# Pooling mix of a two-block kernel: fp32 products replaced by three products of parts, one pooled tile at a time

**Trace summary.** The page is one execution under the profiler, slowest core; times in us unless marked ns, Lnnn a source line. Parts: engine busy times, 40 slices in busy tenths (PEclk is TensorE's granted clock), DMA queues, the critical chain, the costliest instruction groups (busy, mean ns, idle before and its releaser), DMA issues.

```text
span 1777.3 us, 21061 instructions
## 1 busy us (share of the span) xinstructions
PE 1739.0 (98%) x8312; PEld 1415.3 (80%) x8312; DVE 1004.7 (57%) x1237; ACT 622.5 (35%) x804; POOL 448.0 (25%) x288
## 2 busy tenths in 40 slices
PE   8999999999999999999999999999999999999997
PEld 6888888887788888887888766777778788788885
DVE  7343326344677777777785665244536367787323
ACT  5110112124556655556611200000023667772002
POOL 4323322333111011010032322222323322214330
PEclk9999999999999999999999999999999999999998
DMA  5122131141000111100522211112113411336112
GB/s 210 36 71 72 48 130 48 48 166 48 25 31 7 36 36 37 36 6 32 202 90 95 83 36 36 48 53 77 61 66 124 143 48 60 119 118 249 48 36 95
DMA packets 40673, 133.69 MB, mean 75 GB/s; under 512 B 5516, under 2 KB 5900, under 8 KB 40320
## 3 DMA queue, kind: packets, MB, share of 16 engines
q1 hardware_dynamic: 40288, 131.83, 20.9%
q10 hardware_dynamic: 288, 0.52, 0.1%
HBM read 100.61 MB, written 31.59 MB: 74 GB/s over the span
## 4 chain that ended last, share of the span: by engine, by line
PE 88%; DVE 8%; ACT 2%; issue 1%; DMA 0%; DVEq 0%; SPq 0%; ACTq 0%
PE pair L790 49%; PE pair L1004 8%; PE pair L1061 5%; PE aux L1034 4%; PE pair L1047 3%; PE aux L1189 2%; PE pair L1296 2%; PE pair L801 1%; PE pair L856 1%; PE aux L790 1%; PE pair L809 1%; DVE stat_b L2016 1%; PE pair L1281 1%; PE pair L1309 1%; PE aux L1309 1%
## 5 line engine op out<-in xcount | busy, mean ns | idle before, releaser
L695 POOL CAST w_hi<-w_raw 128x1024 fp32r<-128x1024 f32 x106 | 116.1, 1095 | 1143.3 <-issue 1134.3
L790 PE MATMUL pair<-op_hi,w_hi 128*128 128x512 f32 x990 | 311.9, 396 | 0.8 <-DVE op_lo L1797 0.8
L790 PE MATMUL pair<-op_lo,w_hi 128*128 128x512 f32 x990 | 305.6, 390 | 0.0
L790 PE MATMUL pair<-op_hi,w_lo 128*128 128x512 f32 x990 | 305.1, 389 | 0.0
L697 POOL TENSOR_TENSOR w_lo<-w_raw,w_hi 128x1024 fp32r<-128x1024 f32 x106 | 267.7, 2525 | 8.5
L790 PEld LDWEIGHTS pair<-op_hi,w_hi 128*128 128x128 f32 x990 | 185.1, 188 | 49.5 <-issue 12.7
L790 PEld LDWEIGHTS pair<-op_lo,w_hi 128*128 128x128 f32 x990 | 186.2, 188 | 39.0
L790 PEld LDWEIGHTS pair<-op_hi,w_lo 128*128 128x128 f32 x990 | 186.1, 188 | 38.9
L1792 DVE TENSOR_TENSOR pt_lo<-pair,pt_hi 128x1024 fp32r<-128x1024 f32 x60 | 73.4, 1224 | 63.5 <-ACT pt_hi L1537 59.9
L1537 ACT ACTIVATE pt_hi<-pair 128x1024 fp32r<-128x1024 f32 x60 | 61.6, 1026 | 122.7 <-issue 84.1
L1004 PE MATMUL pair<-opb_hi,w_hi 128*128 128x512 f32 x256 | 101.1, 395 | 0.6 <-DVEq L86 0.6
(11 more groups left out here) (364 smaller groups left out, 3061.0 us busy)
## 6 DMA issues: line engine op xcount, KB each, us to landing
w_raw<-weight_units SPq DMA_DIRECT2D x106, 512.0 KB, 3.4
xf<-y_dram SPq DMA_DIRECT2D x12, 512.0 KB, 4.7
x_dram<-xa SPq DMA_DIRECT2D x8, 512.0 KB, 5.9
xc<-x_dram SPq DMA_DIRECT2D x8, 512.0 KB, 6.8
x_dram<-xc SPq DMA_DIRECT2D x8, 512.0 KB, 2.9
y_dram<-y_d SPq DMA_DIRECT2D x8, 512.0 KB, 2.7
mz_dram<-y_d SPq DMA_DIRECT2D x8, 512.0 KB, 2.9
bm_b<-bm_dram SPq DMA_DIRECT2D x8, 512.0 KB, 4.7
```

The source lines that it names most:

```text
L695: pool.tensor_copy(w_hi[:, u % 2, :], w_raw[:, u % 3, :]).then_inc(w_hi_done, 1)
L790: mm = pe.matmul(acc[:, cols], w, x[:, kx, cols], start=(first and k == 0 and n == 0), stop=(last and k == KT - 1 and n == 2))
```

**Starting point.**

| what | value |
|---|---|
| median of 3 runs | 1780.28 us (1779.43 to 1780.86) |
| the profiled execution, its own time | 1779.11 us |
| its span | 1777.3 us |
| granted TensorE clock, mean | 0.993 |
| TensorE busy | 1739.0 us (98%) |
| TensorE weight loads busy | 1415.3 us (80%) |
| VectorE busy | 1004.7 us (57%) |
| ScalarE busy | 622.5 us (35%) |
| GpSimd busy | 448.0 us (25%) |
| chain that ended last | TensorE 88%, VectorE 8%, ScalarE 2%; line 790 49%, line 1189 2% |
| pooling mix, line 1189 | 64 matmul records, median 592 ns |

**Computes.**

```python
POOL_WINDOWS = (2, 4, 8, 16)

def pool_mixer(u, pool_w, pool_scale):
    """u: (B,S,D_POOL) -> (B,S,D_POOL)."""
    B, S, _ = u.shape
    ug = u.reshape(B, S, N_POOL_GROUPS, POOL_GROUP_DIM)
    pooled = jnp.stack([window_mean_minus_self(ug[:, :, g], w) for g, w in enumerate(POOL_WINDOWS)], axis=2)
    mixed = jnp.einsum('bsgc,gcd->bsgd', pooled, pool_w).reshape(B, S, D_POOL)
    return mixed * pool_scale
...
        pool_x, pool_z, m_x, m_z = jnp.split(proj, [D_POOL, 2 * D_POOL, 2 * D_POOL + D_MLSTM], axis=-1)
        y_pool = pool_mixer(pool_x, pool_w[l], pool_scale[l]) * jax.nn.silu(pool_z)
        y_m = mlstm_branch(m_x, conv_w[l], conv_b[l], w_q[l], w_k[l], w_v[l], w_gates[l],
                           b_gates[l], mh_norm_w[l], skip_w[l]) * jax.nn.silu(m_z)
```

**Change tried.**

- The averaged row of one tile at a time is split: ScalarE copies the high part, VectorE subtracts the low part (`pool_parts`, which holds one tile, in the place of `pooled`). The average itself goes into the free one of the two `conv_acc` buffers.
- The group's mixing weights are split in the same way, high part by ScalarE, low part by VectorE over the raw weights.
- A `mix` call takes one pooled tile (k) and makes its share of both output tiles, three products each, into two regions of `aux`. It is placed in the middle of the third and the fourth unit of the group (in the first group the first call stands behind the third unit).
- The waits and counts of the semaphores follow: three counts of `mix_done` to a group instead of two.

```diff
--- before.py
+++ after.py
@@ -223,12 +223,17 @@
         c_rows = keep("c_rows", [P, KT, S])
         conv_acc = keep("conv_acc", [P, 2, S + 2 * PAD])
         pool_pad = keep("pool_pad", [P, S + 2 * PAD])
-        pooled = keep("pooled", [P, 2, S])
+        pooled_start = at[0]
+        pool_parts = keep("pool_parts", [P, 2, S], F32R)
         sz_p = keep("sz_p", [P, S])
         y_d_start = at[0]
         y_d = keep("y_d", [P, 2, S])
+        pw_start = at[0]
         pw_sb = keep("pw_sb", [P, 2, 2, MD])
         gate_rows = keep("gate_rows", [16, S])
+        pw_lo = nc.alloc_sbuf_tensor_at("pw_lo", [P, 2, 2, MD], F32R, offset=pw_start)
+        pw_hi = nc.alloc_sbuf_tensor_at("pw_hi", [P, 2, MD], F32R, offset=at[0])
+
 
         at[0] = op_start
         kw_t = keep("kw_t", [P, 2, 2, S])
@@ -341,6 +346,7 @@
         bdt_ready, weff_done, weff_ready = sem("bdt_ready"), sem("weff_done"), sem("weff_ready")
         u_ready, conv_done, c_ready, gate_done, gate_ready, gate_stored = (
             sem("u_ready"), sem("conv_done"), sem("c_ready"), sem("gate_done"), sem("gate_ready"), sem("gate_stored"))
+        pool_hi_ready, pw_split = sem("pool_hi_ready"), sem("pw_split")
         pooled_ready, mix_done, szp_ready = sem("pooled_ready"), sem("mix_done"), sem("szp_ready")
         zp_scaled, mz_scaled = sem("zp_scaled"), sem("mz_scaled")
         pw_loaded = [sem(f"pw_loaded{i}") for i in range(2)]
@@ -372,6 +378,10 @@
         def wait_job(eng, job):
 
             eng.wait_ge(unit_done, last_unit(job) + 1)
+
+        def window_mean(n):
+
+            return conv_acc[:, (n // 2 + 1) % 2, 0:S]
 
         OP0 = {"even": 0, "y1": KT, "odd": 2 * KT, "y2": 3 * KT, "in": 4 * KT, "y3": 5 * KT}
         UNIT0 = {"even": BASE[0], "y1": BASE[1], "odd": BASE[2], "y2": BASE[3], "in": BASE[4], "y3": BASE[5]}
@@ -1171,24 +1181,43 @@
                     norm_stats(2, acc_c, aux[:, 0:S])
                 if t >= 2:
                     gates(t - 2)
+            def mix(g, k):
+
+                pe.wait_ge(pooled_ready, 2 * (2 * g + k + 1))
+                if k == 0:
+                    pe.wait_ge(pw_split, 2 * g + 2)
+                    if g == 0:
+                        pe.wait_ge(gate_ready, 1)
+                    else:
+                        pe.wait_ge(y_made, Y0["y3"] + 2 * g)
+                for m in range(2):
+                    wh = pw_hi[:, k, m * P:(m + 1) * P]
+                    wl = pw_lo[:, g % 2, k, m * P:(m + 1) * P]
+                    for n, (w, part) in enumerate(((wh, 0), (wh, 1), (wl, 0))):
+                        for half in range(2):
+                            cols = slice(half * HALF, (half + 1) * HALF)
+                            mm = pe.matmul(aux[:, m * S + half * HALF:m * S + (half + 1) * HALF], w,
+                                           pool_parts[:, part, cols], start=(k == 0 and n == 0), stop=(k == 1 and n == 2))
+                    if k == 1:
+                        mm.then_inc(mix_done, 1)
+                if k == 0:
+                    mm.then_inc(mix_done, 1)
+
             for g in range(4):
+                def within(i):
+
+                    if g == 0 and i == 2:
+                        return
+                    elif i >= 2:
+                        mix(g, i - 2)
+
                 for i in range(4):
-                    unit(BASE[4] + 8 + 4 * g + i, BASE[4] + 8 + 4 * g + i, op_hi, op_lo, "in")
+                    unit(BASE[4] + 8 + 4 * g + i, BASE[4] + 8 + 4 * g + i, op_hi, op_lo, "in",
+                         between=(lambda i=i: within(i)))
                     if g == 0 and i < 2:
                         gates(KT - 2 + i)
-                    if i >= 2:
-
-                        m = i - 2
-                        pe.wait_ge(pooled_ready, 2 * g + 2)
-                        pe.wait_ge(pw_loaded[g % 2], 16 * (g // 2 + 1))
-                        if 2 * g + m >= 1:
-                            pe.wait_ge(y_made, Y0["y3"] + 2 * g + m)
-                        for half in range(2):
-                            cols = slice(half * HALF, (half + 1) * HALF)
-                            for k in range(2):
-                                mm = pe.matmul(aux[:, cols], pw_sb[:, g % 2, k, m * P:(m + 1) * P],
-                                               pooled[:, k, cols], start=(k == 0), stop=(k == 1))
-                        mm.then_inc(mix_done, 1)
+                    if g == 0 and i == 2:
+                        mix(0, 0)
             for t in range(KT):
                 unit(BASE[4] + 24 + t, BASE[4] + 24 + t, op_hi, op_lo, "in")
                 if t == KT - 3:
@@ -1597,12 +1626,39 @@
 
             for t in range(KT):
                 conv_silu(t)
+            def pool_hi(n):
+
+                act.wait_ge(pooled_ready, 2 * n + 1)
+                if n == 0:
+                    act.wait_ge(x_stored, 32 * KT)
+                else:
+                    act.wait_ge(mix_done, 3 * (n // 2) + n % 2)
+                link(act.activation(pool_parts[:, 0, :], window_mean(n), ACT.Copy), pool_hi_ready)
+
+            def pool_weights_hi(g):
+
+                act.wait_ge(pw_loaded[g % 2], 16 * (g // 2 + 1))
+                if g == 0:
+                    act.wait_ge(r_stored, 16)
+                else:
+                    act.wait_ge(mix_done, 3 * g)
+                link(act.activation(pw_hi[:, :, :].rearrange("p a b -> p (a b)"),
+                                    pw_sb[:, g % 2, :, :].rearrange("p a b -> p (a b)"), ACT.Copy))
+                signal(pw_split)
+
+            pool_hi(0)
+            pool_weights_hi(0)
             act.wait_ge(gate_done, 1)
             act.wait_ge(consts_d, 80)
             act.wait_ge(r_stored, 16)
             link(act.activation(gate_rows[:, :], aux[0:16, 2 * HALF:4 * HALF], ACT.Identity,
                                  bias=gb_sb[:, :]), gate_ready)
             for n in range(KT):
+                if n % 2 == 0:
+                    if n:
+                        pool_hi(n)
+                        pool_weights_hi(n // 2)
+                    pool_hi(n + 1)
                 act.wait_ge(zp_scaled, n + 1)
                 link(act.activation(sz_p[:, :], sz_p[:, :], ACT.Silu), szp_ready)
             def reversed_row(row):
@@ -2161,25 +2217,31 @@
                         link(dve.tensor_tensor(total[:, 0:left], total[:, 0:left], edge_sb[:, g, 0, 0:left], ALU.mult))
                     link(dve.tensor_tensor(total[:, S - right:S], total[:, S - right:S],
                                          edge_sb[:, g, 1, PAD - right:PAD], ALU.mult))
-                    if g >= 1:
-                        dve.wait_ge(mix_done, 2 * g)
-                    link(dve.scalar_tensor_tensor(out=pooled[:, i, :], in0=total, scalar=1.0 / w,
+                    link(dve.scalar_tensor_tensor(out=window_mean(n), in0=total, scalar=1.0 / w,
                                            in1=pool_pad[:, PAD:PAD + S], op0=ALU.mult,
                                            op1=ALU.subtract), pooled_ready)
+                    dve.wait_ge(pool_hi_ready, n + 1)
+                    link(dve.tensor_tensor(pool_parts[:, 1, :], window_mean(n), pool_parts[:, 0, :],
+                                           ALU.subtract), pooled_ready)
+                    if i == 0:
+                        dve.wait_ge(pw_split, 2 * g + 1)
+                        link(dve.tensor_tensor(pw_lo[:, g % 2, :, :], pw_sb[:, g % 2, :, :], pw_hi[:, :, :],
+                                               ALU.subtract))
+                        signal(pw_split)
                 for i in range(2):
                     n = 2 * g + i
                     token_scaled(BASE[4] + 10 + 4 * g + i, sz_p[:, :], zp_scaled)
-                    dve.wait_ge(mix_done, n + 1)
+                    dve.wait_ge(mix_done, 3 * g + 2 + i)
                     dve.wait_ge(szp_ready, n + 1)
                     if n >= 2:
                         dve.wait_ge(y_stored[n % 2], stored("y3", n - 2))
-                    link(dve.scalar_tensor_tensor(out=y_d[:, n % 2, :], in0=aux[:, 0:S], scalar=col("pool_scale", n),
+                    link(dve.scalar_tensor_tensor(out=y_d[:, n % 2, :], in0=aux[:, i * S:(i + 1) * S], scalar=col("pool_scale", n),
                                            in1=sz_p[:, :], op0=ALU.mult, op1=ALU.mult), y_made)
 
 
 
             dve.wait_ge(gate_stored, 16)
-            dve.wait_ge(mix_done, KT)
+            dve.wait_ge(mix_done, 12)
             link(dve.memset(i_row[:, :], 0.0), rows_clear)
             link(dve.memset(f_row[:, :], 0.0), rows_clear)
             link(dve.memset(mp_row[:, :], 0.0), rows_clear)
```

**Predicted.** TensorE, busy throughout, was taken to bound the kernel: eight shares 0.74 us cheaper give 5.9 us, less a wait of about 1.9 us, leaving 4.0 us. Forecast 1776.2 us, range 1774.3 to 1777.8.

**After the run.** Change in run time: -0.48%.

The changed kernel takes 1771.29 us, the median of four runs (1769.99 to 1775.00), beside 1779.86 us for the kernel before (1779.26 to 1780.86, four runs). The ratio is 0.9952, with a 95% interval of 0.9940 to 0.9965: 8.6 us faster. The profiled execution is the longest of the four, 1775.00 us, with a span of 1773.2 us beside 1777.3 us before; so the two profiles differ by 4.1 us only.

The account below looks back on a forecast made before the run.

Parts of the forecast that it names:

- The main cause: In the pooling stage on TensorE: each of eight shares falls from 3.46 to 2.72 us, 5.9 us less in all.
- the splits stay hidden: Per pooled tile, about 1.1 us more on ScalarE and 1.2 us on VectorE should cost no time.
- some 3.5 us to spare: In the last group, the second tile's parts are ready 15.5 us after its unit; TensorE wants them at 19 us.
- the wait of 1.9 us behind the pooling: At the unit needing the bank freed by the gating: bank free about 1340.7, unit ready 1338.9, so TensorE waits about 1.9 us.
- one serial chain on VectorE: Gate rows' serial VectorE work begins behind the last pooled output, only 3.2 us earlier, and so frees TensorE's bank late.
- the output gains less than TensorE: Last pooled output, held by scaling, SiLU and handover, begins at 1298.1 instead of 1301.34, only 3.2 us earlier.

**Why the prediction was wrong.**

**The main cause was foreseen and nearly right in size.** The prediction took the saving to be in TensorE's own time: a share of the pooling at 3.46 us with float32 products and at 2.72 us with twelve products of parts, 0.74 us for each of eight shares, 5.9 us. In the trace a share fills 2.76 us, each of four groups is 1.39 us shorter (50.45 to 49.06 us), and the whole stage 5.55 us (209.36 to 203.81 us). With float32 products put back alone, in the new place and with all the splits, the kernel took 1769.92 us beside 1764.40 us (both with an earlier burst of narrow products left out), 5.5 us more, and its groups were again 50.45 us. So the cheaper products are the main cause of the measured outcome: 5.5 us of the 8.6 us. The forecast was a gain of 4.0 us, 5.9 us less a wait of 1.9 us; the runs show 5.5 us, no wait, and 3 us more elsewhere.

**That the splits stay hidden** was right. TensorE is busy in all 49.06 us of a group, with 2.8 us more of ScalarE's and 2.5 to 3.9 us more of VectorE's work in it. The prediction gave the last tile's parts some 3.5 us to spare; in the trace they were ready at 1286.27 us, and TensorE took them at 1289.30 us.

**The step that failed is the wait of 1.9 us behind the pooling.** The prediction read the gate rows' work as one serial chain on VectorE from the last pooled output, and let TensorE wait for a bank that this chain frees late. That the output gains less than TensorE was right: counted from the start of the stage it came 2.97 us earlier (3.2 us were estimated), the first m_z scaling behind it 5.55 us. But the output does not hold the chain: its first step on ScalarE stands in order behind the SiLU of the first m_z tile, which goes by TensorE's units. VectorE's first step with ScalarE's result (the rows' combination, `f_row` with `t_row`) follows its first m_z scaling by 8.35 us before and 8.34 us after. VectorE's 7.24 us wait ahead of that scaling shrank to 4.65 us, nothing came later, and TensorE did not wait. With the rows' work begun 2.4 us later still (in the changed kernel without the burst of narrow products), the combination moved by 0.26 us and the kernel took 1764.77 us instead of 1764.40. A row of the trace before hinted at it: a wait of VectorE for TensorE in the middle of the supposed chain. Without this step the forecast would have been 1774.3 us, the lower edge of its range; the measured 1771.29 us still lies 3.0 us below that.

**What the prediction did not reckon with is some 3 us outside the changed stage.** Beside that wait it put everything outside the stage at nothing, without a reason. The medians differ by 8.6 us, the stage by 5.5 us. Part of the rest is TensorE's clock ahead of the change. At 48 products of 16 columns the granted clock fell to its 1.2 GHz level for 6.8 us in one execution of the changed kernel and for 10.2 us in another; the stretch from these products to the second block took 70.31 and 71.93 us, while the pooling stage took 203.79 and 203.81 us, and the two executions took 1772.0 and 1775.0 us. The Trainium skill says in "TensorE: Matmul & The Clock Gate", Part 1, What's actually happening, that the number of slow products with which one kernel starts differs from run to run, depending on where the activity monitor stands when the kernel starts. The traces agree that the number differs: at 0.43 us apiece, the first ten products ran slow in an execution of the kernel before, and the first fourteen in one of the changed kernel, which has the same instructions there. That this position also sets the later falls is shown by no run; two executions of the kernel before had their three falls within 0.1 us of each other.

A set of runs in which the two kernels lay 9.0 us apart (1780.33 and 1771.34 us) divides as follows. The products are 5.5 us. Another 2.1 us went when the 48 narrow products were left out of both kernels, all but the last, which left 6.9 us (1771.31 to 1764.40 us). The last 1.4 us stayed with float32 products put back, again without the narrow products (1771.31 to 1769.92 us); it is about as much as the four runs of each spread (0.9 and 1.8 us).

**Left open** is why the kernel before loses more there. Its mean clock was 0.992 to 0.995 in every run where it is recorded, that of the changed kernel 0.995 to 0.997 in seven of eight, and the instructions ahead of the pooling stage are the same. The mean does not size the loss, as it also counts the last 7.6 to 10.6 us of the profiles, where the clock is low and TensorE has nothing left to do. Another part can be seen near 828 us, where TensorE is idle for 2.55 us: a fall of the clock followed in all three profiles of the kernel before, with or without the narrow products, but in only two of five of the changed code. About 0.4 us is seen behind the last VectorE operation in every profile of the changed code (2.5 us to the end of the span instead of 2.9 to 3.0). The three profiles of the kernel before have a packet of the instruction queue (q14) 1.0 to 1.5 us ahead of the end and the five of the changed code have none, a lead that no run tested. So 5.5 us are shown to come from the products, and the other 3 us are located in part, without a proof that the change caused them.

**What to carry to other kernels.**

Cost a product by what a long row of them takes, not by its record: here a share made of products of parts took 0.69 us less than one of the float32 products that they replace, and the splits cost nothing where TensorE alone ends last. Before a chain of work is called serial, look in it for a wait on an engine that moves with the change: that wait may be what holds the chain. It is not all slack: with 2.29 us of VectorE's wait left, another path to ScalarE's first step, the loads of the rows, already ended last by 0.29 us. And when medians differ by more than the changed stage does, compare the granted clock of the stretches that did not change, not its mean over the execution.

**What the runs showed of the hardware that was not expected.**

In the profile of the kernel before, a burst of 48 products of 16 columns took 6.74 us and counted as busy, and yet the granted clock fell to 0.50 within it; products of 512 columns behind it then took 0.43 us apiece (two in 0.85 us) instead of 0.23 us until the clock came back. An idle stretch of TensorE of 2.55 us, near 828 us, was followed by a fall in five of the eight profiles and by none in three, at the same length. It ended at 830.14 to 830.72 us in the five and at 830.79 to 831.05 us in the three. From there to the next common wait of TensorE, near 842 us, the five took 12.4 to 12.6 us and the three 11.0 us, so this fall costs 1.4 to 1.5 us.
